# Issue order in the opening of a hybrid decoder layer: input rows, value slabs, decay products and turned keys

### Which function is being tuned?

```python
h = rmsnorm(x, norm_w)
proj = h @ w_in                       # D_MODEL = 2048, D_IN = 5648
a_u, a_v, a_g, b_q, b_k, b_v, b_r, b_g, x_q, x_g = jnp.split(proj, split_points(), axis=-1)
log_a = jax.nn.log_sigmoid(b_r @ b_wa + b_ba) / 16          # decays of the linear attention
# per chunk: cum = cumsum(log_a); S = exp(cum_end) * S + (k * exp(cum_end - cum))^T v
o_b, s_new = gla(b_q, b_k, b_v, log_a, s0)
o_a = spatial_gating(a_u, rmsnorm(a_v), w_s, b_s)           # chunks of 128 positions
o_x = memory_attention(x_q, mem_k, mem_v)                   # 256 memory rows
y = x + concat([o_a * silu(a_g), o_b * silu(b_g), o_x * silu(x_g)]) @ w_out
```

### What does the change do?

In the opening, SyncE asks for the first four tiles with nothing between them (before, tiles 2 and 3 waited for part 1 of the first value slab), and for the fifth once part 0 of the second slab is there (before: part 1). GpSimd issues all four parts of the second slab behind the scaling of tile 1. TensorE warms up with 16 instead of 12 products, runs tile 0's value products of parts 0 and 1 alone, and turns tile 1 behind them. In the prefix, the decay products of block 0 go ahead of the transposes of tile 14, and ScalarE copies block 0's turned keys ahead of block 1's exponentials.

```diff
--- before.py
+++ after.py
@@ -455,15 +455,20 @@
                 ins.then_inc(S["kp_tr"], up("kp_tr", b))
                 held[f"T{b % 2}"] = ("kob_p", b)
 
-            warm(12)
+            warm(16)
             rows_tr(0)
             warm(8)
-            rows_tr(1)
             wv = [W[2], W[3]]
-            for part in range(4):
+            for part in range(2):
                 pe.wait_ge(S[f"v0_{part}"], at(f"v0_{part}"))
                 value(0, 0, part, part)
-                value(0, 1, part, part)
+            rows_tr(1)
+            pe.wait_ge(S["v0_2"], at("v0_2"))
+            value(0, 0, 2, 2)
+            value(0, 1, 0, 2)
+            pe.wait_ge(S["v0_3"], at("v0_3"))
+            value(0, 0, 3, 3)
+            value(0, 1, 3, 3)
             rows_tr(2)
             pe.wait_ge(S["v1_0"], at("v1_0"))
             value(1, 0, 0, 0)
@@ -490,11 +495,11 @@
             for t in range(5, 9):
                 rows_tr(t + 5)
                 value(1, t)
-            rows_tr(14)
             banks(0, 1, 2)
             gate_ring["banks"] = [3, 4, 5]
             pe.wait_ge(S["w_r"], at("w_r"))
             decay("p", 0)
+            rows_tr(14)
             pe.wait_ge(S["ws"], last("ws"))
             z("p", 0)
             keys("p", 0, 0)
@@ -951,8 +956,8 @@
             square(16)
             softplus("p", 1)
             r_copy("p", 2)
+            kob_prefix(0)
             prefix_decay(1)
-            kob_prefix(0)
             softplus("p", 2)
             r_copy("p", 3)
             prefix_decay(2)
@@ -1521,11 +1526,9 @@
             pool.tensor_copy(out=row16[:], in_=ident_f[:, 16:17]).then_inc(S["cst"], up("cst", "row16"))
             pool.wait_ge(S["cst"], at("cst", "mhalf"))
             rows(0)
-            load_v(1, 0)
-            load_v(1, 1)
             rows(1)
-            load_v(1, 2)
-            load_v(1, 3)
+            for part in range(4):
+                load_v(1, part)
             pool.dma_start(out=rw[:], in_=dr["w_r"]).then_inc(S["w_r"], up("w_r", by=16))
             pool.affine_select(out=maskT[:], in_=ones_f[:, 0:128], pattern=[[1, 128]], compare_op=ALU.is_ge, fill=0.0, base=0,
                                channel_multiplier=-1).then_inc(S["cst"], up("cst", "maskT"))
@@ -1744,14 +1747,12 @@
 
             load_rows(0)
             sp.dma_start(out=normw[:], in_=dr["normw"]).then_inc(S["nw"], up("nw", by=16))
-            load_rows(1)
-            sp.wait_ge(S["v0_1"], at("v0_1"))
-            load_rows(2)
-            load_rows(3)
+            for i in range(1, 4):
+                load_rows(i)
             sp.dma_start(out=bwa[:], in_=dr["bwa"]).then_inc(S["ws"], up("ws", "bwa", by=16))
             sp.dma_start(out=ws_f[:], in_=dr["wsT"]).then_inc(S["ws"], up("ws", "t", by=16))
             sp.dma_start(out=wss_f[:], in_=dr["wsTs"]).then_inc(S["ws"], up("ws", "s", by=16))
-            sp.wait_ge(S["v1_1"], at("v1_1"))
+            sp.wait_ge(S["v1_0"], at("v1_0"))
             for i in range(4, 17):
                 load_rows(i)
             sp.dma_start(out=memw[:], in_=dr["memw"]).then_inc(S["cdma"], up("cdma", "memw", by=16))
```

### Where does the old version spend its time?

One profiled execution on the slowest core, in us unless ns is written; L12 is line 12 of the kernel. 1 busy time (PEld: TensorE's weight loads), 2 busy tenths in 40 slices (PEclk: granted clock), 3 DMA queues, 4 the chain that ended last, 5 costly groups with the idle time before them and its releaser, 6 DMA issues.

```text
span 670.0 us, 13211 instructions; the slowest of 8 cores (661.0 to 670.0 us)
## 1 busy us (share of the span) xinstructions
PE 630.4 (94%) x4869; PEld 382.8 (57%) x4869; DVE 277.0 (41%) x525; ACT 221.0 (33%) x493; POOL 176.7 (26%) x264
## 2 busy tenths in 40 slices
PE   4599988999999979999999999999999999999995
PEld 2366667755666648555556666666655544444443
DVE  1127566565445003333225544256335553433334
ACT  3148455675511112211125545353312202111122
POOL 4448551002520043022054543332221100000001
PEclk7889998999999979999999999999999999999998
DMA  8999966003099976999867599399999423453333
GB/s 181 232 289 311 250 165 77 2 1 90 37 103 161 211 92 110 211 210 212 172 116 128 91 154 169 52 146 144 185 223 165 73 87 126 169 192 142 125 126 125
DMA packets 60893, 98.04 MB, mean 146 GB/s; under 512 B 2720, under 2 KB 45728, under 8 KB 56096
## 3 DMA queue, kind: packets, MB, share of 16 engines
q0 software_dynamic: 47184, 44.18, 48.9%
q1 hardware_dynamic: 13360, 52.65, 23.5%
q10 hardware_dynamic: 288, 0.39, 0.2%
HBM read 125.49 MB, written 15.89 MB: 211 GB/s over the span
## 4 chain that ended last, share of the span: by engine, by line
PE 75%; DMA 14%; POOL 4%; issue 3%; ACT 2%; DVE 1%; SPq 0%; ACTq 0%; DVEq 0%; POOLq 0%
PE P L354 36%; PE P L820 19%; PE P L360 8%; DMA W<-w_in 4%; DMA xf<-xp 4%; PE P L529 3%; DMA W<-w_v 3%; DMA ck<-ckT 2%; POOL x_tok L1504 2%; PE P L409 2%; DMA xf<-xpre 1%; PE T L378 1%; PE P L659 1%; PE P L564 1%; POOL nrs L1498 1%
## 5 line engine op out<-in xcount | busy, mean ns | idle before, releaser
L354 PE MATMUL P<-hT,W 128*128 128x384 bf16 x1536 | 262.1, 328 | 4.8 <-DMA W<-w_in 3.5
L354 PEld LDWEIGHTS P<-hT,W 128*128 128x128 bf16 x1536 | 147.8, 98 | 103.3 <-issue 12.4
L820 PE MATMUL P<-wo,branchT 128*128 128x512 bf16 (+1 forms) x592 | 124.7, 373 | 0.0
L820 PEld LDWEIGHTS P<-wo,branchT 128*128 128x128 bf16 x592 | 57.8, 98 | 66.3
L910 ACT ACTIVATE branchT<-P 128x384 bf16<-128x384 f32 x48 | 23.4, 490 | 100.6 <-PE P L354 95.2
L1441 DVE TENSOR_TENSOR ysl<-P,xres 128x512 f32<-128x512 f32 (+1 forms) x37 | 25.1, 677 | 73.8 <-PE P L820 73.7
L427 PE MATMUL P<-W,hT 128*128 128x384 bf16 x288 | 50.5, 332 | 0.5 <-DVE hT L1149 0.5
L360 PE MATMUL P<-W,hT 128*128 128x384 bf16 x288 | 48.2, 326 | 0.0
L849 ACT ACTIVATE x_tok<-xf 128x2048 bf16<-128x2048 f32 x17 | 32.5, 1909 | 47.6 <-DMA xf<-xp 34.6
L1122 ACT ACTIVATE xres<-ysl 128x2048 f32<-128x2048 f32 x8 | 15.3, 1910 | 95.0 <-DVE ysl L1441 95.0
L1149 DVE TENSOR_TENSOR hT<-T,normw_c 128x1024 bf16<-128x1024 bf16 x18 | 21.1, 1218 | 45.1 <-PE T L378 45.1
(11 more groups left out here) (190 smaller groups left out, 757.3 us busy)
## 6 DMA issues: line engine op xcount, KB each, us to landing
W<-w_in POOLq DMA_DIRECT2D x12, 1536.0 KB, 22.6
xf<-xp SPq DMA_DIRECT2D x8, 1024.0 KB, 13.9
xf<-xpre SPq DMA_DIRECT2D x8, 1024.0 KB, 11.1
wo<-w_out POOLq DMA_DIRECT2D x4, 2048.0 KB, 46.5
xres<-xp SPq DMA_DIRECT2D x8, 1024.0 KB, 5.3
yp<-ysl SPq DMA_DIRECT2D x8, 1024.0 KB, 4.1
S0f<-s SPq DMA_DIRECT2D x16, 288.0 KB, 9.3
ss<-S0f SPq DMA_DIRECT2D x16, 288.0 KB, 7.9
```

The source lines that it names most:

```text
L354: ins = pe.matmul(P[b][0:m, 0:n], lhsT=w[:, k, c0:c0 + m], rhs=act_T[:, k, t0:t0 + n], start=(k == 0), stop=(k == 15))
L820: ins = pe.matmul(P[b][:, 0:n], lhsT=branchT[:, k, t * 128:(t + 1) * 128], rhs=wo[c0 // 512][:, k, c0 % 512:c0 % 512 + n], start=(k == 0), ...
```

### How fast was the old version?

| | before |
|---|---|
| time, median of 3 runs (lowest) | 666.53 us (665.13) |
| profiled execution, its own time | 671.37 us |
| its span, slowest core (all cores) | 670.0 us (661.0 to 670.0) |
| TensorE busy | 630.4 us, 94% |
| VectorE, ScalarE, GpSimd busy | 41%, 33%, 26% |
| chain that ended last | PE 75%, DMA 14%, POOL 4%, issue 3% |
| mean granted TensorE clock by core | 0.979 to 0.986 |

### What was predicted before the run?

The prediction took the opening to be bound by transfers, with full DMA engines and TensorE waiting for scaled rows. Its terms, 0 + 0.7 + 2.1 + 1.6 = 4.4 us, took 666.5 to 662.1 us; predicted 662, range 657 to 667.

### Faster or slower?

The kernel needs nearly the same time, 0.46% less.

| | before | after |
|---|---|---|
| median of 20 runs each (lowest) | 667.88 us (665.13) | 665.03 us (662.41) |
| ratio after to before, 95% interval | | 0.9954 [0.9941, 0.9967] |
| profiled execution, its own time; span of its slowest core | 671.37; 670.0 us | 665.35; 664.0 us |
| spans of all cores, least to greatest | 661.0 to 670.0 us | 656.8 to 664.0 us |
| TensorE busy | 630.4 us, 94% | 631.1 us, 95% |

What follows compares the result with a forecast made beforehand.

Steps and rivals of the forecast that it cites:

- the idle: Prefix, last row's transposes: TensorE stands idle 2.09 us for the copy of turned keys; copy first saves 2.1 us.
- That is another 1.6 us, if the clock stays up.: Prefix, behind the copy's idle: TensorE runs slower (16 transposes 1.86 against 1.05 us); keeping the clock up saves 1.6 us.
- Everything behind follows in TensorE's order: Behind the prefix: later slab loads are released by TensorE's steps, so the gain should reach the kernel's end.
- The decays ahead of tile 14's transposes: Prefix: block 0's decay products done in a 0.86 us wait start gate products about 0.8 us earlier; counted 0.7 us.
- The opening's new order: Opening: reordered requests only shuffle who waits in a full DMA queue; 0 us, with 2 us either way.
- The way to the slower side: Opening: second slab, asked for at 20 instead of 13 us, delays rows from the fifth on; about 670 us.

### Why was the prediction nearly right, and which term was too big?

The forecast was 662 us, in 657 to 667, from 4.4 us of gain. Measured were 665.0 us and a ratio of 0.9954 [0.9941, 0.9967], about 3.1 us. Of the 2.9 us between forecast and measured time, 1.4 us lie in the start: the forecast went from 666.5 us, the median of 3 runs, and the median of 20 is 667.9 us. Where a start or a stretch is told as a median, it is that of the eight cores. Term by term:

- **The main cause of the gain is the earlier copy of the turned keys.** With it alone the kernel took 0.9955 [0.9936, 0.9975] of the time before, 3.0 us on the slowest core, about as much as the whole change; on the mean of the eight cores it won 2.1 us of the whole change's 3.5. The forecast was 2.1 us for the idle in which TensorE waited for this copy and 1.6 us for the clock. The idle was right: on the median core the last tile's transposes moved 2.3 us closer to those of tile 14.
- **The step that failed is "That is another 1.6 us, if the clock stays up."** It was read from one core. After this wait of 2.1 us three of eight cores of the kernel before fell to half clock (1.2 instead of 2.4 GHz) for part of what follows, and so did 12 of 24 cores over three kernels (this one counted in) that keep the late copy and leave that wait empty: the turning of block 3's keys came 19.9 us after the last tile's transposes there, and 18.3 us after them on the others. So the term is worth 1.6 us on half of the cores. With the idle left in and filled with transposes that nobody needs, all eight cores took 18.3 us, the mean core won 0.9 us and the ratio was 0.9983 [0.9963, 1.0003], 1.1 us on the slowest core and not clear of zero.
- **"Everything behind follows in TensorE's order" missed a wait.** With the transposes earlier, VectorE has its 2.35 us of work on them just when the next block's scans come up, and TensorE waits 0.54 us for the first step of the first scan. That gives back 0.6 us on every core: 18.88 instead of the 18.27 us at full clock. So on the mean core the copy should be worth 2.3 - 0.6 + 0.9 = 2.6 us; measured were 2.1 us there, and 3.0 us (1.7 to 4.3) on the slowest core.
- **The decays ahead of tile 14's transposes** were put at 0.7 us, from gate products that start 0.8 us earlier. Alone they gave 0.9989 [0.9973, 1.0006], and 0.9 us on the mean core. In the trace the gate products start 1.4 us earlier and stay so up to the first own key products; counted from tile 13's transposes in the same run, 1.0 us of that belongs to the edit. In the time of the slowest core the effect is of the expected size but not clear of zero.
- **The opening's new order** was put at 0 us, because the DMA engines are full and TensorE waits for rows. The second half was read too widely: the rows cited for it show TensorE waiting at 80 to 90 us (8.43 of 10 us busy), but busy all 10 us at 40 to 50 us. Alone the new order gave 1.0006 [0.9989, 1.0024]. The third tile came at 20.2 instead of 28.6 us (core 2), the fifth at 43.4 instead of 44.5 us. The reason was tested by taking 0.75 MB of the key slab out of the kernel after: tile 14's transposes then started at 87.6 instead of 91.4 us, the ratio fell to 0.9874 [0.9844, 0.9904] and the mean core won 3.8 us. The reason may not be the whole of it, though. Tile 12's transposes start at 82.1 us with the new order and at 82.6 to 83.4 us in four kernels with the old one, yet tile 14's do not start earlier in the kernel after. One part is that the decay products (0.6 us) now run ahead of them. Another may be the clock: TensorE, further ahead now, waits for tile 12 for up to 3.9 us in one piece, and on four of eight cores its clock fell. On these, tile 14's transposes came 9.3 to 10.5 us behind tile 12's; on the other four 8.0 to 9.7 us. In the kernels with the old order no core of 32 lost its clock there; with the new order alone two of eight did. With that wait filled, tile 14's transposes started at 90.5 us, but kernels with one and the same opening differ by 0.8 us in this start, and the time (0.9942 [0.9917, 0.9966]) can't tell the filled kernel from the kernel after. So this cost of the clock stays unproven. What the new order adds beside the earlier copy and decays stays open too, since those two were not run together without it; the mean-core gains leave 3.5 - 2.1 - 0.9 = 0.5 us for it.
- **The way to the slower side** (the value slab so late that the fifth tile and the prefix slip, 670 us) did not happen. TensorE did wait 4.7 us for parts of the value slabs, but these waits took the place of longer ones for tiles (8.0 instead of 16.4 us; core 6 after, core 2 before).

The Trainium skill, "DMA: Bandwidth & Descriptors", section "Queues, rings and completion order", says that each DMA engine takes turns between the queues that have work, packet by packet. The trace agrees in that the two queues hold each other up: with four tiles in flight at once the third was there 8.4 us earlier, and the second part of the first value slab, in the other queue, reached TensorE only at 22.0 us (core 2), where before SyncE's wait for that part was over by 18.8 us. No run here shows the turns themselves.

On the clock, the Trainium skill, "TensorE: Matmul & The Clock Gate", section "What's actually happening", says that the throttled clock is the default and that the monitor runs freely, so that the moment of a change varies from run to run. The trace agrees in that one and the same wait of 2.09 us cost some cores the clock and others not: core 1 before did the 16 transposes behind it in 1.05 us, core 2 in 1.86 us.

### What carries over to other kernels?

Look for a copy that frees a bank for the engine on the critical path and yet stands behind work that waits for somebody else; moving it ahead here cost 0.6 us in a new wait and gave most of the gain. Read a clock term from all cores before it goes into a sum, since a short wait drops the clock on some of them only, and look for what the shifted engine will now meet elsewhere. Reordering requests in a full DMA queue here moved waits about and gathered short ones into a long one, with no gain in time of its own; taking 0.75 MB out moved the last tiles by 3.8 us. And run the parts of a change in pairs too, when the sum of the single ones is to say what each is worth.

### What did the runs show of the hardware?

- An idle of 2.09 us was enough for TensorE to fall to half clock, on 12 of 24 cores, though it had been busy at full clock up to that point; filled down to 0.42 us (core 2), it cost none of eight. The length of an idle alone did not decide: one of 3.40 us (core 4 of the kernel after) cost no clock.
- At half clock 16 transposes of 128x128 took 1.86 instead of 1.05 us, and 16 products with 384 columns 4.71 instead of 2.76 us.
- Transposes of the identity into a bank that nobody reads kept the clock up: the granted clock from 108 to 125 us was 1.00 on all eight cores with them, and 0.90 on three of eight without.
